# Pool tails of a hybrid mixer block: a queue of their own, with a quota over three groups

**Profiler page.** How to read it: one execution, slowest core, us unless ns; L and a number is a source line. 1 busy time by engine, 2 the same in 40 slices (tenths; PEclk the granted TensorE clock), 3 DMA queues, 4 the chain that set the end, 5 groups by cost and what they waited for, 6 DMA issues and landing times.

```text
span 1506.5 us, 19996 instructions; the slowest of 8 cores (1499.8 to 1506.5 us)
## 1 busy us (share of the span) xinstructions
PE 1445.9 (96%) x6885; PEld 650.0 (43%) x6885; DVE 1071.3 (71%) x1665; ACT 290.6 (19%) x475; POOL 276.4 (18%) x288
## 2 busy tenths in 40 slices
PE   8999999899999999999999999999999999999993
PEld 3444444344444444444444344434443444444441
DVE  2767887766676778766777887788778876886454
ACT  3611011121122123330011111111111111111143
POOL 0210000000000026730000320032003200320065
PEclk9999999999999999999999999999999999999997
DMA  9745435366556577554455455545554555455525
GB/s 235 146 72 85 84 56 78 53 86 94 79 82 90 86 194 170 84 82 76 75 90 91 76 81 90 90 75 81 91 91 74 81 90 92 77 81 90 89 58 202
DMA packets 26162, 143.04 MB, mean 95 GB/s; under 512 B 3024, under 2 KB 3280, under 8 KB 11472
## 3 DMA queue, kind: packets, MB, share of 16 engines
q0 software_dynamic: 17568, 116.40, 49.9%
q1 hardware_dynamic: 8496, 25.37, 5.1%
HBM read 249.77 MB, written 8.39 MB: 171 GB/s over the span
## 4 chain that ended last, share of the span: by engine, by line
PE 89%; issue 3%; DVE 3%; POOL 2%; DMA 1%; ACT 1%; POOLq 0%; DVEq 0%; SPq 0%; ACTq 0%
PE ps L416 74%; PE ps L619 9%; DVE arena L397 3%; PE ps L1251 2%; PE ps L1166 2%; PE ps L566 2%; POOL arena L397 2%; DMA arena<-x_t 1%; PE ps L590 1%; ACT arena L407 0%; DVE arena L403 0%; ACT ps L407 0%; PE ps L549 0%; ACT L407 0%; POOLq L251 0%
## 5 line engine op out<-in xcount | busy, mean ns | idle before, releaser
L416 PE MATMUL ps<-arena 128*128 128x512 bf16 x5360 | 1173.3, 381 | 30.1 <-DVE arena L397 28.7
L416 PEld LDWEIGHTS ps<-arena 128*128 128x128 bf16 x5360 | 522.1, 98 | 677.6 <-issue 65.1
L397 DVE TENSOR_TENSOR arena<-ps,arena 128x512 f32<-128x512 f32 (+2 forms) x660 | 451.6, 699 | 274.5 <-PE ps L416 196.6
L397 DVE TENSOR_TENSOR arena<-arena 128x1024 bf16<-128x1024 bf16 (+6 forms) x713 | 480.1, 708 | 18.6 <-ACT arena L407 6.0
L397 POOL TENSOR_TENSOR arena<-arena 128x512 f32<-128x512 f32 (+1 forms) x162 | 210.9, 1315 | 224.6 <-DVE arena L397 164.1
L437 POOL DMA_DIRECT2D arena<-wpack x105 | 56.9, 542 | 821.6 <-PE ps L416 547.3
L400 ACT COPY arena<-ps 128x512 f32<-128x512 f32 (+1 forms) x134 | 74.0, 560 | 438.1 <-PE ps L416 348.5
L619 PE MATMUL ps<-arena 128*128 128x512 bf16 x640 | 140.2, 379 | 2.7 <-POOL arena L397 2.2
L407 ACT ACTIVATE arena<-arena 128x512 f32<-128x512 f32 (+1 forms) x139 | 86.0, 625 | 246.1 <-DVE arena L397 203.2
L397 DVE TENSOR_TENSOR arena<-arena,ps 128x512 f32<-128x512 f32 x106 | 72.6, 684 | 69.4 <-PE ps L416 69.3
L619 PEld LDWEIGHTS ps<-arena 128*128 128x128 bf16 x640 | 62.1, 98 | 79.5 <-issue 6.7
(11 more groups left out here) (28 smaller groups left out, 110.7 us busy)
## 6 DMA issues: line engine op xcount, KB each, us to landing
arena<-wpack POOLq DMA_DIRECT2D x106, 1024.0 KB, 9.6
arena<-x_t SPq DMA_DIRECT2D x8, 1024.0 KB, 15.2
arena<-x_t SPq DMA_DIRECT2D x16, 512.0 KB, 14.2
out<-arena SPq DMA_DIRECT2D x32, 256.0 KB, 3.2
arena<-wpack POOLq DMA_DIRECT2D x16, 320.0 KB, 4.9
arena<-x_t SPq DMA_DIRECT2D x1, 128.0 KB, 2.6
prm<-sparams SPq DMA_DIRECT2D x1, 64.0 KB, 2.7
pos_sb<-pos SPq DMA_DIRECT2D x1, 8.0 KB, 11.9
```

The source lines that it names most:

```text
L397: em.op(eng, lambda e: e.tensor_tensor(out=out, in0=a, in1=b, op=op), reads, writes)
L416: ins = e.matmul(out, lhs(k), rhs(k), start=(start and k == 0), stop=(k == n - 1), skip_group_check=True)
```

**Starting point.**

| what | value |
|---|---|
| median of three runs | 1507.72 us |
| the profiled execution | 1508.08 us, span 1506.5 us |
| spans of the cores | 1499.8 to 1506.5 us |
| TensorE busy | 1445.9 us, 96% |
| VectorE busy | 1071.3 us, 71% |
| ScalarE, GpSimd busy | 19%, 18% |
| chain that ended last | TensorE 89%, issue 3%, VectorE 3% |
| TensorE's waits before the groups' products | 30.1 us, of which 28.7 us for VectorE |

**Computes.**

```python
h = rmsnorm(x, norm1_g)
b_a, c_a, v_a, v_b, g_a, g_b = split(h @ w_in)
u = causal_depthwise_conv(c_a * v_a, conv_w, conv_b)
y_a = (b_a * u) @ w_a_out
# v_b has 4 groups of 256 channels; trailing windows of 2, 4, 8, 16 frames
p = window_sum(v_b) / frames_in_window - v_b
y_b = einsum("bsgc,gcd->bsgd", p, w_pool) * pool_scale
m = sigmoid(g_a + ba) * y_a + sigmoid(g_b + bb) * y_b
x = x + m @ w_o
x = x + swiglu(rmsnorm(x, norm2_g))
return rmsnorm(x, final_g)
```

**Modification.** The tails of the pool units that run as groups (units 6, 10 and 14) go into a second queue, `slow`. After its share of `queue`, each step takes from `slow` its length divided by seven times the groups left, less the step, rounded up. The number of groups left is set to three, or to two after the last pool unit, and falls by one at the end of each group. The tails of the first pool unit, which does not run as a group, stay in `queue`.

```diff
             queue = deque()
+            slow = deque()
+            slowleft = {"n": 0}
...
                         c()
                     pump(-(-len(queue) // (7 - s + 7 * left)))
+                    for _ in range(-(-len(slow) // max(1, 7 * slowleft["n"] - s))):
+                        slow.popleft()()
+                slowleft["n"] -= 1
                 return urg[6]
...
-            def pool_tail(j, s, g):
+            def pool_tail(j, s, g, queue=queue):
...
-                    urg[6].append(lambda idx=idx: pool_tail(2 * idx, 0, idx))
-                    urg[6].append(lambda idx=idx: pool_tail(2 * idx + 1, 1, idx))
+                    def tails(idx=idx):
+                        pool_tail(2 * idx, 0, idx, slow)
+                        pool_tail(2 * idx + 1, 1, idx, slow)
+                        slowleft["n"] = 3 if idx < 3 else 2
+                    urg[6].append(tails)
```

**Outcome.** New time over old: 0.9967, so close to no change.

The changed kernel took 1503.84 us (median of 7 runs) against 1508.91 us for the kernel before (7 runs). The ratio is 0.9967, with a 95% interval of 0.9955 to 0.9978: 5.0 us less, 3.3 to 6.8 us by the interval. Some runs, one of the seven here, take longer because the cores of one die show a lower granted clock; they count in the medians and are left out of every ratio.

What follows compares the result with a forecast made beforehand. The prediction took TensorE to bound the kernel, waiting only for VectorE where the change acts. Its terms, 0.3 + 1.5 = 1.8 us off 1507.7, gave 1505.9 us, range 1503.0 to 1508.2.

Steps and rivals of the forecast that it cites:

- fifth product: Fifth of a group's seven eight-matmul products, waiting for VectorE's bank read; to start about 1.5 us earlier after pool unit four.
- The rounding: In the slow queue's share: rounded up, it gives one entry per step, gone after 6, 8 or 10 steps.
- The moved entry: After the fourth pool unit, only the last tail entry, 1.52 us, slips behind the read at 277.99.
- the wait behind the third pool unit's tails: The 2.64 us wait stays, save 0.29 us of earlier VectorE idle time that tail adds now fill.
- the matmuls behind the wait of 5.00 us: They run slowly, 64 in 16.55 us against 40 in 8.79, which should hide a later wait.
- A small wait: In the group after the second pool unit, where all six entries stay, the forecast said no wait stood.
- The sixth product: The slipped entry stands ahead of the read at 279.19 and may bound this product; slow matmuls should hide that.
- The sum: Over the third and fourth pool units' tails: 0.3 + 1.5 = 1.8 us off 1507.7.

**Why the prediction was right on the side and the range, and short on the size.**

**The main cause.** In the second group after each pool unit TensorE's fifth product waited for VectorE to read a bank, and the read stood behind tail work in VectorE's program order. The change shortened that backlog in two ways: it put up to three tail entries off into the next group, and it put another operation (a weight sum or the read of a bank) between tail entries that depend on each other. Behind the fourth pool unit's tails the fifth product started 2.29 us earlier. The closing entry that slipped behind the read is 1.52 us of this, and the four pairs that were split are 0.79 us, as measured with the dependence alone cut: 2.31 us in sum. On the typical core the stretch in which the change acts, from unit 8 (the second group after the first of these pool units) to the end of the gate units, fell from 373.7 to 369.92 us, 3.8 of the measured 5.0 us (interval 3.3 to 6.8).

**The rounding was read rightly.** The forecast said that the quota, rounded up, gives one entry per step until they are gone, so that the tails are not spread over three groups. The waits of 1.91 and 3.37 us that stayed bear that out, and with an even quota the kernel took 1500.51 us, with no wait over 1.02 us in the groups behind the pool units.

**The moved entry was sized rightly.** The forecast took 1.52 us off the wait of 5.00 us, for the one closing entry that slips behind the read, and the sum above closes with it. No run moves this entry alone: with the entries put off and the order of before kept, the fifth product began 1.51 us earlier, but there two pairs that were split and 0.29 us of idle time nearly cancelled.

**The first term that was missed: neighbours that depend on each other.** The forecast summed tail work by the lengths of its operations, as if their order did not matter, and so let the wait behind the third pool unit's tails fall by 0.29 us and the start of the fifth product behind the fourth's come 1.5 us earlier. They moved by 0.73 and 2.29 us. With the adds' chain cut and nothing else changed, a pair of adds held VectorE for 2.29 us and not 2.49 us, the wait of 2.63 us became 2.24 us, and behind the fourth unit's tails the fifth product began 0.79 us earlier. With only the order changed, 2.63 us became 2.03 us. The Trainium skill's page "VectorE: DVE Perf Modes" says under "The DRAIN you can't avoid" that a semaphore after each operation, measured on eight copies, costs nothing extra. Here it does where the next operation waits for it, because it reads what the one before wrote: 0.20 us for each pair.

**The second term that was missed: the clock behind the wait.** The forecast saw that the matmuls behind the wait of 5.00 us ran slowly, but used it only to hide the next wait. TensorE spent about 6.8 us at half clock around the end of that wait before, and about 3.4 us after. Neither half of the change does this alone: with only the entries put off the wait was 4.14 us and the half clock still lasted about 6.8 us on seven of eight cores, and with only the order changed the wait stayed at 4.99 us. The two alone shortened the stretch from the fourth pool unit to the end of the gate units by about 0.1 us (order) and 1.1 us (putting off), both together by 2.85 us. The Trainium skill's page "TensorE: Matmul & The Clock Gate" describes, in its Part 1, a gate that passes half of the clock's pulses once the array has idled and all of them after it has been busy again; the granted clock of 0.50 and 1.00 in windows around the wait agrees.

**A small wait was overlooked.** In the group behind the second pool unit's tails the forecast saw no wait; 0.25 us stood there, and it is gone with the change.

**The sixth product.** The forecast expected the slipped entry to stand ahead of the next read, hidden by the slow matmuls. It was nearly so: a wait of 0.2 to 0.42 us for VectorE showed on four of eight cores.

**The range held partly by luck.** The sum was 1.8 us, below the interval of 3.3 to 6.8 us, and the forecast put 0.73 on a change within 0.2% and only 0.22 on the gain above it that came. The lower end of the range, 1503.0 us, stood for a gain of 4.7 us from the 1507.7 us known then. The gain was 5.0 us; 1503.84 us lies inside because the kernel before, run again, took 1508.91 us.

**What stays open.** In the two profiled executions the cores' spans fell by 4.2 us on average (1504.7 to 1500.5) and the stretch from unit 8 by 4.1 us, so there the stretch gives nearly the whole gain. The 0.3 us between 3.8 and 4.1 is of two cores of before, which behind the wait of 2.64 us ran 24 matmuls in 7.03 us in place of 5.34; after, behind 1.91 us, none did. Over all runs that count in the ratio the mean span of the cores fell by 5.3 us (1505.1 to 1499.8). Where the further 1 us lies in the runs that were not profiled was not found; it is no larger than what the means of single runs differ by (1504.2 to 1506.0 us before).

**What to carry to other kernels.**

When one engine waits for another's in-order backlog, count the backlog up to the very operation that ends the wait: work that is put off helps only if it comes to stand behind that operation. Give out low-priority work by a quota that really spreads it (a share rounded up gives one per step until nothing is left), and put independent work between operations that feed each other. Value a wait together with the stretch of half clock behind it: here shortening a wait from 5.00 to 4.14 us left that stretch as long on seven of eight cores, and to 3.37 us halved it.

**What was not expected of the hardware.**

On VectorE an add of some 1037 columns that reads the result of the add right before it costs 0.20 us more than one that does not (2.49 against 2.29 us for the pair). The length of the half-clock stretch did not follow the wait smoothly: about 6.8 us behind waits of 5.00 us, and of 4.14 us on seven of eight cores; about 3.4 us behind one of 3.37 us; and none behind waits of at most 1.02 us in these groups. In between it differed from core to core: behind 2.63 us two of eight cores of the kernel before ran 24 matmuls in 7.03 us in place of 5.34, with only the order changed one did behind 2.03 us, and none did behind 1.91 us.
